# A top-k bisection on VectorE: each halving placed as three steps with semaphores of their own

**Profiler page.** One profiled execution on the slowest core, in us unless ns is written; L12 is line 12 of the kernel. 1 busy time (PEld: TensorE's weight loads), 2 busy tenths in 40 slices (PEclk: granted clock), 3 DMA queues, 4 the chain that ended last, 5 costly groups with the idle time before them and its releaser, 6 DMA issues.

```text
span 2039.2 us, 32551 instructions; the slowest of 8 cores (2019.4 to 2039.2 us)
## 1 busy us (share of the span) xinstructions
PE 1968.5 (97%) x11766; PEld 1033.4 (51%) x11766; DVE 1005.9 (49%) x1779; ACT 634.0 (31%) x1127; POOL 132.9 (7%) x254
## 2 busy tenths in 40 slices
PE   4999999999899999999999999999999999999999
PEld 3895443334444555764458854444444444444444
DVE  2532212678777886016542465523554355523553
ACT  3643564878676654240000521100111001100110
POOL 0010001010000000000000000000000000000000
PEclk9999999999999999999999999999999999999999
DMA  8660338775343455842998344345443454335345
GB/s 210 189 114 8 58 79 146 99 104 84 84 110 93 112 130 139 210 85 46 247 230 211 65 83 83 73 84 92 81 85 63 85 93 92 73 70 103 67 88 180
DMA packets 77787, 221.61 MB, mean 109 GB/s; under 512 B 15232, under 2 KB 17920, under 8 KB 73280
## 3 DMA queue, kind: packets, MB, share of 16 engines
q0 software_dynamic: 36000, 137.37, 39.7%
q1 hardware_dynamic: 41632, 82.16, 12.4%
HBM read 328.27 MB, written 29.88 MB: 176 GB/s over the span
## 4 chain that ended last, share of the span: by engine, by line
PE 89%; DMA 5%; DVE 2%; ACT 2%; issue 1%; POOL 0%; ACTq 0%; DVEq 0%; SPq 0%; POOLq 0%
PE ps L1332 41%; PE ps L1354 25%; PE ps L1367 15%; PE ps L1418 2%; DMA arena<-w_in 2%; PE ps L1463 2%; PE ps L1449 1%; DMA gscr<-arena 1%; PE ps L1430 1%; PE ps L1390 1%; DMA arena<-w_out 1%; DVE arena L1686 1%; PE ps L1375 1%; ACT arena L1504 1%; DMA arena<-x_perm 1%
## 5 line engine op out<-in xcount | busy, mean ns | idle before, releaser
L1332 PE MATMUL ps<-arena 128*128 128x512 bf16 (+3 forms) x5568 | 991.4, 333 | 10.8 <-DMA arena<-w_in 4.7
L1332 PEld LDWEIGHTS ps<-arena 128*128 128x128 bf16 (+2 forms) x5568 | 533.0, 99 | 370.0 <-issue 45.5
L1354 PE MATMUL ps<-arena 128*128 128x512 f16 x2352 | 510.1, 380 | 5.5 <-DVE arena L2007 4.4
L1354 PEld LDWEIGHTS ps<-arena 128*128 128x128 f16 x2352 | 230.3, 98 | 285.1 <-issue 9.3
L1367 PE MATMUL ps<-arena 128*128 128x512 bf16 x1408 | 304.5, 379 | 7.2 <-DVE arena L2000 7.2
L1367 PEld LDWEIGHTS ps<-arena 128*128 128x128 bf16 x1408 | 137.5, 98 | 174.3 <-issue 9.1
L2007 DVE TENSOR_TENSOR arena<-arena,ps 128x512 f32<-128x512 f32 x128 | 87.2, 687 | 218.2 <-PE ps L1367 218.2
L1791 DVE TENSOR_SCALAR_CACHE_REDUCE arena<-arena 128x2048 bf16<-128x2048 f32 (+6 forms) x112 | 172.6, 1541 | 5.2
L1566 ACT ACTIVATE arena<-ps,arena 128x512 bf16<-128x512 f32 (+1 forms) x272 | 159.4, 660 | 33.9 <-PE ps L1418 32.3
L1650 ACT ACTIVATE arena<-ps 128x512 f32<-128x512 f32 x42 | 25.1, 597 | 328.4 <-PE ps L1354 328.4
L1663 ACT ACTIVATE arena<-arena 128x512 f32<-128x512 f32 x63 | 39.7, 630 | 272.7 <-DVE arena L1977 150.6
(11 more groups left out here) (133 smaller groups left out, 1280.9 us busy)
## 6 DMA issues: line engine op xcount, KB each, us to landing
arena<-w_in POOLq DMA_DIRECT2D x96, 512.0 KB, 9.5
arena<-w_gate POOLq DMA_DIRECT2D x44, 512.0 KB, 6.9
arena<-w_up POOLq DMA_DIRECT2D x44, 512.0 KB, 9.0
arena<-x_perm SPq DMA_DIRECT2D x16, 1024.0 KB, 6.7
gscr<-arena SPq DMA_DIRECT2D x64, 256.0 KB, 3.4
arena<-gscr SPq DMA_DIRECT2D x64, 256.0 KB, 7.7
arena<-w_down POOLq DMA_DIRECT2D x16, 1024.0 KB, 7.7
arena<-x_perm SPq DMA_DIRECT2D x32, 256.0 KB, 15.8
```

Of the source, the lines that this page charges most:

```text
L1332: ins = e.matmul(out, lhs(c), rhs(c), start=(c == 0), stop=(c == u.mms - 1))
L1354: ins = e.matmul(psb[u.bank], lhs[:, c, :], rhs[:, c, :], start=(first and c == 0), stop=(c == 7), skip_group_check=not first)
```

**Timings so far.**

| | us |
|---|---|
| Time, median of 3 runs | 2035.74 |
| Range of the runs | 2033.6 to 2409.58 |
| Profiled execution | 2040.98 |
| Its span (slowest core, core 7) | 2039.2 |
| Spans of the 8 cores | 2019.4 to 2039.2 |
| PE busy | 1968.5 (97%) |
| DVE busy | 1005.9 (49%) |
| ACT busy | 634.0 (31%) |
| First and last count of a halving | 390.1 to 796.6 |

**Task.**

```python
head_scores = jax.nn.relu(jnp.einsum('bqhd,bsd->bqhs', qib, k_idx_f))
score = jnp.einsum('bqhs,bqh->bqs', head_scores, wib) * idx_scale          # (B,QB,S)
score = jnp.where(causal[None], score, -jnp.inf)
_, sel = lax.top_k(score, n_sel)                                           # (B,QB,K)
k_sel = k[b_ix, sel]
v_sel = v[b_ix, sel]
...
p = jax.nn.softmax(logits, axis=-1).astype(v.dtype)
return jnp.einsum('bhqk,bqkhd->bqhd', p, v_sel)
```

**Patch.** The step `halve` of the list becomes three steps, `count`, `side` and `move`, which the planner places one by one with costs and earliest starts of their own. Each has a semaphore of its own, and the next one waits for it just ahead of its instruction, where before each instruction was followed at once by a wait for its own end. The three instructions themselves stay as they are, and so do their number and operands. Since the planner's clocks change, the order of other work around them can change too.

```diff
+        self.halved = 0.0
...
-            self.bis = list(range(NIT + 1))
+            self.bis = [(it, part) for it in range(NIT) for part in ('count', 'side', 'move')] + [(NIT, '')]
             return True
-        if self.bis[0] == NIT and k < 7 and (k + 1) not in self.turned:
+        if self.bis[0][0] == NIT and k < 7 and (k + 1) not in self.turned:
             return False
-        it = self.bis.pop(0)
+        it, part = self.bis.pop(0)
         if it < NIT:
-            o.add('halve', k, it)
-            self.run('DVE', 0.92 + Sk / 960.0)
+            o.add('halve', k, it, part)
+            self.run('DVE', {'count': 0.26 + Sk / 960.0, 'side': 0.2, 'move': 0.27}[part],
+                     self.halved - self.LAT + {'count': 0.12, 'side': 0.18, 'move': 0.1}[part])
+            self.halved = self.t['DVE']
...
-                    k, it = p
+                    k, it, step = p
                     Sk = 256 * (k + 1)
+                    n = 16 * (7 - k) + it
                     hits = m01 if k == 7 else hits8
-                    link(e.tensor_scalar(out=hits[:, 0:Sk], in0=acc[k % 2][:, 0:Sk], scalar1=cMid, scalar2=None, op0=ALU.is_ge,
-                                         op1=ALU.add, accum_out=cCnt))
-                    link(e.tensor_scalar(out=cG, in0=cCnt, scalar1=255.5, scalar2=-0.5, op0=ALU.is_ge, op1=ALU.add))
-                    link(e.scalar_tensor_tensor(out=cMid, in0=cG, scalar=wj[:, it:it + 1], in1=cMid, op0=ALU.mult,
-                                                op1=ALU.add))
+                    if step == 'count':
+                        q.wait_ge(H['moved'], n)
+                        e.tensor_scalar(out=hits[:, 0:Sk], in0=acc[k % 2][:, 0:Sk], scalar1=cMid, scalar2=None, op0=ALU.is_ge,
+                                        op1=ALU.add, accum_out=cCnt).then_inc(SEM['counted'])
+                    elif step == 'side':
+                        q.wait_ge(H['counted'], n + 1)
+                        e.tensor_scalar(out=cG, in0=cCnt, scalar1=255.5, scalar2=-0.5, op0=ALU.is_ge,
+                                        op1=ALU.add).then_inc(SEM['sided'])
+                    else:
+                        q.wait_ge(H['sided'], n + 1)
+                        e.scalar_tensor_tensor(out=cMid, in0=cG, scalar=wj[:, it:it + 1], in1=cMid, op0=ALU.mult,
+                                               op1=ALU.add).then_inc(SEM['moved'])
                 elif kind == 'mask':
...
                     q.wait_ge(H['mtr'], turned)
+                    q.wait_ge(H['moved'], 16 * (8 - k))
```

More of the change, by code:

```diff
@@ L1049 @@
        'zadd', 'z_out', 'act_chain', 'dve_chain']
-    + ['nsq', 'ident16', 'tdiff', 's1', 's2', 's3', 's4', 'p1', 'u2', 'u3', 'c22', 'c21', 'c12', 'silu', 'amul']
+    + ['counted', 'sided', 'moved', 'nsq', 'ident16', 'tdiff', 's1', 's2', 's3', 's4', 'p1', 'u2', 'u3', 'c22', 'c21', 'c12', 'silu', 'amul']
 )
```

**After the run.** The kernel now needs 0.59% more time.

| | before | after |
|---|---|---|
| Median, us (19 executions each) | 2035.27 | 2046.53 |
| Ratio after to before, 95% interval | | 1.0059, 1.0042 to 1.0076 |
| Span of the profiled execution, us | 2039.2 | 2044.2 |
| Spans of the 8 cores, us | 2019.4 to 2039.2 | 2031.7 to 2044.2 |
| PE busy, us | 1968.5 | 1966.1 |

The change made the kernel 11.3 us slower, 0.6%.

The account below looks back on a forecast made before the run. TensorE was taken to bound the kernel from 390 to 800 us, its work unchanged. Of 16.3 us idle and 7 us clock loss, 2 us idle was counted as gained: 2035.7 - 2 = 2034 us, range 2020 to 2048.

Parts of the forecast that it names:

- TensorE as what bounds the kernel: From 390 to 800 us TensorE is busy for 393.68 of 410 us, VectorE for 323.39.
- more attention is placed early: With a faster VectorE, less filling is placed early; remaining projection matmuls run dense behind the attention, TensorE's work sum unchanged.
- up to 35 us in the gaps of the halvings: VectorE gaps within and after each of 112 halvings, about 0.3 us each, 35 us at most, nearly all off the path.
- 2 us of idle time as gained: TensorE's idle time from 390 to 800 us, 16.3 us in all, was to shrink by 2 us.
- the one wait for a masked tile: TensorE's one clear wait for a masked tile, 5.1 us, which may go or come back elsewhere.
- The strongest way to the other side: Reordering adds three or four gate-store or late-mask places, 5 us idle plus 3.5 us clock each: 2064 us; over 2% slower 0.03.

**Why the prediction was wrong.**

The prediction was 2034 us, a little faster, range 2020 to 2048. It came out slower, 2046.5 us against 2035.3 (ratio 1.0059, 1.0042 to 1.0076): inside the range, on the other side.

The main cause of the 11 us is the place that the planner gave the bisection. The diff bills a halving 0.73 us of work plus 0.40 us of earliest starts, 1.13 us plus the columns, where it had billed 0.92 (the planner is the Python code that lays out the order of all work from estimated costs); and it offers the planner a third of a halving at a time, which shortens its lookahead. VectorE does no more than before (1005.5 us busy against 1005.9), but first to last count took 427 us in place of 399. That this is the cause was shown by runs that change nothing but the planner's numbers: the old kernel with only the number 0.92 made 1.13 took 1.0098 of its time (1.0043 to 1.0153), with nothing split; the changed kernel with these earliest starts at zero took 0.9989 (0.9933 to 1.0045); the changed kernel with only its lookahead made 2.5 us in place of 1.5 took 2027 to 2031 us in three executions, faster than any of the old kernel on the same chip.

Step by step:

- The prediction took TensorE as what bounds the kernel from 390 to 800 us. Right. TensorE's idle time and clock explain the result: 27.1 us against 15.3 per core, 11.8 us of difference for 11.3 measured.
- It held that with a faster VectorE more attention is placed early, and that what is left of the projections runs dense behind it, so that the sum of TensorE's work stays and idle time only shrinks. This is the step that failed. The bisection was placed later, not earlier, and for a later one there has to be enough filling left. The old kernel had 84 gate matmuls, 18.3 us, behind the last piece of attention. The bisection took some 28 us longer, more than those 18; the gates were used up at 821 us, and the last tile's attention ran bare until 833. That tail cost 6.0 us of idle time and 3.0 us of clock, 9 of the 11.8 us. The prediction took a stock of 18 us for an endless one; the trace before has its size: on the slowest core the last gate was read by ScalarE at 829.6 us, and the last attention product started at 808.7.
- It had VectorE gain up to 35 us in the gaps of the halvings, nearly all off the path. The order came out the other way, since the planner's clock for a halving grew: the prediction had read the gaps in the trace and not added up the costs in the diff. The gaps are not shorter either: with the new semaphores and nothing placed in between, 0.79 us pass from the reading of a count to the next count, as before. The part that is really freed was never looked at by it. The old way of linking waited for each move's end before anything else could start; without that wait, and with the old order, the kernel took 0.9938 (0.9882 to 0.9994), in medians 2028.8 us in place of 2037.3. With the wait alone put back it took 2034.7 and 2035.2 us, as the old one (two executions, no interval), and the average of 32 core spans came within 0.9 us of the old kernel's (6.1 us below it without the wait). So the change is a gain of some 8 us in its semaphores and a loss of some 20 us in its order. The 20 us are worked out, 11 + 8, not measured in one run.
- Its sum took 2 us of idle time as gained, since the one wait for a masked tile may go. That wait of 5.1 us did go. Other waits took its place: for gates that ScalarE read late, behind a staging buffer's store, 9.4 us on the slowest core from 390 to 780 us, against 2.4 on the slowest core before from 390 to 800. In place of 2 us less, idle time and clock loss grew by 11.8 us.
- The strongest way to the other side was given as gate stores and late masks with 5 us of idle time and 3.5 us of clock each, three or four of them. The kind was right: there was one such place more, the tail, with 6.0 and 3.0 us. The size was not, 2064 us against 2046.5. Waits in the middle of the stage, most of them for gates, carry the rest: a run with the split billed 0.92 in all had almost no bare tail (1.2 to 1.8 us) and still took 1.0027 (1.0016 to 1.0038), with 15.5 to 22.4 us of idle time from 500 to 780 us.

What stays open: why the split with the starts at zero (2035 to 2041 us) does not show the 8 us that the semaphores bring in the old order. It has 9.7 to 15.2 us of idle time from 500 to 780 us against 3.7 to 9.3; which of its moved operations does that was not looked for. Splitting alone does not forfeit the gain: with the longer lookahead the split kernel has it.

**What to carry to other kernels.**

Where a planner with estimated costs lays out the order, a change of its numbers is a change of the kernel: add up what a unit of work costs before and after in the planner's own clock, times the number of units, before looking at what the hardware saves. Ask how much filling work is left where the critical stage ends; while some is left a delay is hidden, and what goes past it is paid in idle time, here on seven of eight cores in clock too. A semaphore of its own pays where the old one made unrelated work wait, and it can be had without moving anything.

**What the runs showed that was not expected.**

- An operation of VectorE that does not need the one before starts earlier if no wait stands between. Behind a move of 0.22 us, an independent masking started 0.14 us after the move's start without the wait and 0.40 us with it. The Trainium skill, page "VectorE: DVE Perf Modes", section "The DRAIN you can't avoid", says of eight tensor_copy chained with and without semaphores that "the semaphore costs nothing extra here", and also that "A next op that is not held starts earlier". The traces agree with the second, 0.14 us behind the start of an operation of 0.22. The first does not carry over to this small operation: the wait costs 0.26 us at this place, and 9.1 us over 48 places. The measurement decides.
- On seven of eight cores the clock fell right behind small stalls. 5.2 us of idle time, no piece of it longer than 2.6 us, between matmuls of 128 columns from 820 to 840 us went with a granted clock of 0.83, 3.4 us lost. On the eighth, core 6, the same stalls up to the same 2.6 us went with no fall. It was idle for 7.6 us from 780 to 900 us; the others had 9.4 to 10.5 us of idle time and clock loss together, so that the fall cost an estimated 2 to 3 us net, by this one core.
